# Down products late in a group, a Fourier layer by half of the frequencies, and turns of the identity in TensorE's waits around norms

### What does this kernel compute?

```python
def fourier_mix(h, w):
    B, N, D = h.shape
    hg = h.astype(jnp.float32).reshape(B, N, FOURIER_GROUPS, D // FOURIER_GROUPS)
    f = jnp.fft.fft2(hg, axes=(1, 3), norm='ortho').real.astype(h.dtype).reshape(B, N, D)
    return f @ w
...
    # moe: gates are nonzero for two experts of each token, both in one group of four
    g = jnp.einsum('bnd,edf->bnef', h, w_gate)
    u = jnp.einsum('bnd,edf->bnef', h, w_up)
    a = jax.nn.silu(g) * u * gates[..., None].astype(h.dtype)
    return jnp.einsum('bnef,efd->bnd', a, w_down)
...
    # trunk, in each of the four layers
        h = rms_norm(x, norm1_g[i]) * (1 + sc1) + sh1
        m = ...   # pool_mix, attention or fourier_mix
        x = x + g1 * m
        h = rms_norm(x, norm2_g[i]) * (1 + sc2) + sh2
        x = x + g2 * moe(h, router_w, router_b, moe_w_gate[i], moe_w_up[i], moe_w_down[i])
```

### Which lines change?

1. In a group, the down products of experts 1, 2 and 3 come after the gate-up products of expert 3. The ring's order follows. `act` gets three buffers (in a part of `gb`), and the down products use two banks of PSUM in turn.
2. The Fourier layer takes 65 cosine and 63 sine columns over the tokens instead of 128 and 128, multiplies those by the channel matrices into a cosine part and a sine part, and unfolds the frequencies to all 128 by a product with a constant matrix of ones and minus ones.
3. `keep_busy(n)` puts n transposes of the identity, 128 columns each, into a bank of PSUM that nobody reads: 30 in layer 3 before the second gates, 14 at each of the three ends of a layer's experts.

```diff
@@ -70,7 +70,7 @@
 GROUP_UNITS = [
     (kind, e, h)
-    for block, e in (("gu", 0), ("gu", 1), ("dn", 0), ("gu", 2), ("dn", 1), ("gu", 3), ("dn", 2), ("dn", 3))
+    for block, e in (("gu", 0), ("gu", 1), ("dn", 0), ("gu", 2), ("gu", 3), ("dn", 1), ("dn", 2), ("dn", 3))
     for kind, h in ([("gate", 0), ("up", 0), ("gate", 1), ("up", 1)] if block == "gu" else [("dn", 0), ("dn", 1)])
 ]
 NU = len(GROUP_UNITS)
...
@@ -118,6 +118,10 @@
 B_ADA = B_G
 TURNED_BANKS = [B_T, B_Y, B_G]
+DOWN_BANKS = [B_G, B_Y]
+ACTS = 3
 GATES_W = 2 * GROUP
 TURNED_W = SEQ + GATES_W
...
@@ -176,14 +180,23 @@
     attn[:, 0, :] = np.where(ok, 0.0, MASKED)
     attn[i, 1, (i // GRID_W) * GRID_W + GRID_W - 1 - cq] = 1.0
     four = np.zeros((P, 2 * P + 2 * 512), np.float32)
+    half = SEQ // 2
     wn = 2 * np.pi * np.outer(i, i) / SEQ
-    four[:, 0:P] = np.cos(wn) / np.sqrt(SEQ)
-    four[:, P:2 * P] = -np.sin(wn) / np.sqrt(SEQ)
+    four[:, 0:half + 1] = np.cos(wn[:, 0:half + 1]) / np.sqrt(SEQ)
+    four[:, half + 1:SEQ] = -np.sin(wn[:, 1:half]) / np.sqrt(SEQ)
     c = np.arange(256)
     wc = 2 * np.pi * np.outer(c, c) / 256
     both = np.concatenate([np.cos(wc), np.sin(wc)], axis=1) / 16.0
-    four[:, 2 * P:] = both.reshape(2, P, 512).transpose(1, 0, 2).reshape(P, 1024)
+    four[:, P:P + 1024] = both.reshape(2, P, 512).transpose(1, 0, 2).reshape(P, 1024)
+    n = np.arange(half + 1)
+    four[n, P + 1024 + n] = 1.0
+    n = n[1:half]
+    four[n, P + 1024 + SEQ - n] = 1.0
+    four[half + n, P + 1024 + n] = 1.0
+    four[half + n, P + 1024 + SEQ - n] = -1.0
     return {"k_base": base, "k_pool": pool.reshape(P, 512), "k_attn": attn.reshape(P, 256), "k_four": four}
...
@@ -219,9 +232,11 @@
         rw = sb("rw", [P, DB, 32])
         rb = sb("rb", [P, E])
         gb = sb("gb", [P, NSEQ, D])
         bias = gb.rearrange("p s (h k) -> p (s h) k", k=P)
         y = gb[:, 0, :].rearrange("p (s d) -> p s d", s=NSEQ)
+        acts = gb[:, 1, 0:ACTS * FB * SLOTS].rearrange("p (a j c) -> p a j c", a=ACTS, j=FB)
         g2x = sb("g2x", [P, NSEQ, HALF])
         grow = sb("grow", [P, 2, 512])
         rows = sb("rows", [P, 512])
...
@@ -277,7 +292,7 @@
             onehotT = sb("onehotT", [P, GROUP * NSEQ, TURNED_W], F32R, moe)
             gu = sb("gu", [P, FB, P], F32, moe)
             sg = sb("sg", [P, FB, SLOTS], F32, moe)
-            act = sb("act", [P, FB, SLOTS], F32, moe)
+            sb("moe_end", [P, FB, SLOTS], F32, moe)
         with ExitStack() as moe2:
             sb("moe2_hT", [P, DB, T], F32, moe2)
...
@@ -321,7 +336,8 @@
             sb("fr_hT", [P, DB, T], F32, fr)
             sb("fr_xh", [P, NSEQ, D], F32, fr)
-            fsum = sb("fsum", [P, 2, DB, T], F32, fr)
+            fsum = sb("fsum", [P, DB, T], F32, fr)
+            fpart = sb("fpart", [P, NSEQ, D], F32, fr)
             fT = sb("fT", [P, DB, T], F32, fr)
             sb("fr_experts", [P, 3 * D + 64], F32, fr)
             kfour = sb("kfour", [P, 2 * P + 1024], F32, fr)
...
@@ -441,7 +461,9 @@
         XR_BEFORE = [0, 4, 8, 12]
-        SPECTRUM_BANKS = [6, 7, 4, 5]
+        SUM_BANKS = [0, 1, 2, 0]
+        SPECTRUM_BANKS = [(4, 5), (6, 7)]
+        UNFOLD_BANKS = [1, 2, 4, 6]
         def bank_before(i):
...
                     ins.then_inc(s_f1a, 1)
             def fourier(l):
-                for g in range(4):
+                for g in range(0, 4, 2):
                     ac.wait_ge(s_f2, g + 1)
-                    nc.scalar.activation(fT[:, 2 * g:2 * g + 2, :], ps[:, SPECTRUM_BANKS[g], :].rearrange("p (d t) -> p d t", d=2),
+                    nc.scalar.activation(fpart[HD:P, :, g * 256:(g + 1) * 256],
+                                         ps[HD:P, SPECTRUM_BANKS[g % 2][1], :].rearrange("p (s d) -> p s d", s=NSEQ),
                                          ACT.Copy).then_inc(s_f2a, 1)
+                    ac.wait_ge(s_f2a, g + 1)
+                    nc.scalar.activation(fpart[0:HD + 1, :, g * 256:(g + 1) * 256],
+                                         ps[0:HD + 1, SPECTRUM_BANKS[g % 2][0], :].rearrange("p (s d) -> p s d", s=NSEQ),
+                                         ACT.Copy).then_inc(s_f2a, 1)
+                for g in range(0, 4, 2):
+                    ac.wait_ge(s_f3, g + 1)
+                    nc.scalar.activation(fT[:, 2 * g:2 * g + 2, :], ps[:, UNFOLD_BANKS[g], :].rearrange("p (d t) -> p d t", d=2),
+                                         ACT.Copy).then_inc(s_f3a, 1)
                 gate_rows(l)
                 projected(l)
...
@@ -827,14 +860,15 @@
                     nc.scalar.activation(onehotT[:, 3 * i:3 * i + n, :].rearrange("p e t -> p (e t)"),
                                          ps[:, TURNED_BANKS[i], 0:n * TURNED_W], ACT.Copy).then_inc(s_ohs, 1)
                 silu(0)
-                for e in range(1, GROUP - 1):
-                    copy_gate_up(e)
-                    high_y(e - 1)
-                    silu(e)
-                copy_gate_up(GROUP - 1)
-                silu(GROUP - 1)
-                high_y(GROUP - 2)
-                high_y(GROUP - 1)
+                copy_gate_up(1)
+                high_y(0)
+                silu(1)
+                copy_gate_up(2)
+                silu(2)
+                copy_gate_up(3)
+                silu(3)
+                for e in range(1, GROUP):
+                    high_y(e)
             base = 0
             for l in range(DEPTH):
...
@@ -1089,22 +1123,35 @@
             def token_sums(l):
                 v.wait_ge(s_mod, 3 * l + 1)
-                for b in range(1, DB, 2):
-                    v.wait_ge(s_f1, b + 1)
-                    for s in range(NSEQ):
-                        ins = v.tensor_scalar(fsum[:, :, b, s * SEQ:(s + 1) * SEQ],
-                                              ps[:, b % 3, s * T:(s + 1) * T].rearrange("p (i n) -> p i n", i=2),
-                                              amul[:, l, 0, b, s:s + 1], None, ALU.mult)
+                for j in range(1, 4, 2):
+                    v.wait_ge(s_f1, j + 1)
+                    for b in (2 * j, 2 * j + 1):
+                        for s in range(NSEQ):
+                            at = (b % 2) * T + s * SEQ
+                            ins = v.tensor_scalar(fsum[:, b, s * SEQ:(s + 1) * SEQ], ps[:, SUM_BANKS[j], at:at + SEQ],
+                                                  amul[:, l, 0, b, s:s + 1], None, ALU.mult)
                     ins.then_inc(s_f1d, 1)
-                    if b % 4 == 3:
-                        v.wait_ge(s_f1a, (b + 1) // 2)
-                        v.wait_ge(s_f1d, (b + 1) // 2)
-                        first = fsum[:, 0, b - 3:b + 1, :].rearrange("p b (s n) -> p b s n", s=NSEQ)[:, :, :, 0]
-                        v.scalar_tensor_tensor(first, mods[:, l, b - 3:b + 1, :], SEQ ** 0.5, first, ALU.mult, ALU.add).then_inc(s_f1s, 1)
+                    v.wait_ge(s_f1a, j // 2 + 1)
+                    v.wait_ge(s_f1d, j // 2 + 1)
+                    first = fsum[:, 2 * j - 2:2 * j + 2, :].rearrange("p b (s n) -> p b s n", s=NSEQ)[:, :, :, 0]
+                    v.scalar_tensor_tensor(first, mods[:, l, 2 * j - 2:2 * j + 2, :], SEQ ** 0.5, first, ALU.mult, ALU.add).then_inc(s_f1s, 1)
             def fourier(l):
+                def spectrum(g):
+                    v.wait_ge(s_f2, g + 1)
+                    v.tensor_copy(fpart[HD:P, :, g * 256:(g + 1) * 256],
+                                  ps[HD:P, SPECTRUM_BANKS[g % 2][1], :].rearrange("p (s d) -> p s d", s=NSEQ)).then_inc(s_f2d, 1)
+                    v.wait_ge(s_f2d, g)
+                    v.tensor_copy(fpart[0:HD + 1, :, g * 256:(g + 1) * 256],
+                                  ps[0:HD + 1, SPECTRUM_BANKS[g % 2][0], :].rearrange("p (s d) -> p s d", s=NSEQ)).then_inc(s_f2d, 1)
                 ada_rows(9, l, bases[l])
+                spectrum(1)
                 ada_mods(9)
+                spectrum(3)
+                for g in range(1, 4, 2):
+                    v.wait_ge(s_f3, g + 1)
+                    v.tensor_copy(fT[:, 2 * g:2 * g + 2, :], ps[:, UNFOLD_BANKS[g], :].rearrange("p (d t) -> p d t", d=2)).then_inc(s_f3d, 1)
                 projected(l, "four", 2, (4, 5, 6, 7))
             def low(l, i):
...
@@ -1260,7 +1307,7 @@
                     def product(e):
                         v.wait_ge(s_silu, it4 + (e + 1))
-                        v.tensor_tensor(act[:, :, :], sg[:, :, :],
+                        v.tensor_tensor(acts[:, e % ACTS, :, :], sg[:, :, :],
                                         ps[:, B_T, :].rearrange("p (j c) -> p j c", c=P)[:, :, SLOTS:2 * SLOTS],
                                         ALU.mult).then_inc(s_prod, 1)
...
@@ -1269,7 +1316,7 @@
                         v.wait_ge(s_used, used(EXPERTS_AT[l] + AT_IN_GROUP[("dn", e, 1)], l, it))
                         v.wait_ge(s_y, it8 + (2 * GROUP + 2 * e))
                         for s in range(NSEQ):
-                            v.scalar_tensor_tensor(y[:, s, :], ps[:, B_Y, :], gslot[:, e:e + 1], g2x[:, s, :],
```

(123 more changed lines are left out.)

### Where does the old version spend its time?

How to read it: one execution, slowest core, us unless ns; L and a number is a source line. 1 busy time by engine, 2 the same in 40 slices (tenths; PEclk the granted TensorE clock), 3 DMA queues, 4 the chain that set the end, 5 groups by cost and what they waited for, 6 DMA issues and landing times.

```text
span 1362.2 us, 18042 instructions
## 1 busy us (share of the span) xinstructions
PE 1262.6 (93%) x6561; PEld 577.5 (42%) x6561; DVE 391.1 (29%) x867; ACT 329.9 (24%) x690; POOL 39.3 (3%) x77
## 2 busy tenths in 40 slices
PE   3876999999999998999999898999999889999996
PEld 1433344343657544343443454443443344434432
DVE  1340222222233315132222404322231443222314
ACT  2231122221322223121221313122221351222212
POOL 3010000000000001000000000000000000000000
PEclk9888999999999999999999999999999989999998
DMA  9999999999987899899999988899999998999994
GB/s 374 419 419 420 421 421 420 423 420 422 344 349 303 338 413 402 338 421 420 422 421 422 416 326 342 334 411 420 423 421 422 415 422 323 416 420 423 421 422 187
DMA packets 87259, 535.19 MB, mean 393 GB/s; under 512 B 11192, under 2 KB 13336, under 8 KB 25760
## 3 DMA queue, kind: packets, MB, share of 16 engines
q1 hardware_dynamic: 82336, 527.47, 94.8%
q0 software_dynamic: 3120, 5.23, 1.1%
q10 hardware_dynamic: 1744, 1.73, 0.4%
HBM read 532.26 MB, written 2.12 MB: 392 GB/s over the span
## 4 chain that ended last, share of the span: by engine, by line
PE 80%; DMA 10%; DVE 6%; issue 2%; ACT 2%; SPq 1%; DVEq 0%; ACTq 0%
PE ps L1798 29%; PE ps L1842 14%; DMA ring<-in_moe_w_up_dram 6%; PE ps L1784 5%; PE ps L1346 4%; PE ps L1480 4%; PE ps L1444 4%; PE ps L1854 4%; PE ps L1489 2%; DMA xh<-in_moe_w_up_dram 2%; DMA ring<-in_ada_w_dram 2%; PE ps L1827 2%; PE ps L1416 1%; PE ps L1815 1%; PE ps L1372 1%
## 5 line engine op out<-in xcount | busy, mean ns | idle before, releaser
L1798 PE MATMUL ps<-ring,xg 128*64 128x512 f32 x992 | 456.4, 603 | 23.1 <-DMA ring<-in_moe_w_up_dram 12.1
L1800 PE MATMUL ps<-ring,xg 128*64 128x512 f32 x992 | 454.4, 601 | 0.0
L1798 PEld LDWEIGHTS ps<-ring,xg 128*64 128x64 f32 x992 | 129.0, 138 | 277.1 <-issue 269.4
L1842 PE MATMUL ps<-ring,act 128*64 128x512 f32 x992 | 224.6, 593 | 6.3 <-DVE act L1263 6.1
L1272 DVE SCALAR_TENSOR_TENSOR gb<-ps,gslot,g2x 128x512 f32<-128x512 f32 x128 | 90.2, 747 | 367.5 <-PE ps L1842 367.5
L1842 PEld LDWEIGHTS ps<-ring,act 128*64 128x64 f32 x992 | 73.3, 137 | 142.2 <-issue 127.5
L1800 PEld LDWEIGHTS ps<-ring,xg 128*64 128x64 f32 x992 | 128.4, 137 | 0.0
L821 ACT ACTIVATE y_hi<-gb 128x512 fp32r<-128x512 f32 x128 | 77.2, 626 | 196.3 <-DVE gb L1272 118.0
L1346 PE MATMUL ps<-ring,cact 128*32 128x512 f32 x768 | 94.0, 628 | 7.9 <-ACT cact L616 5.3
L808 ACT ACTIVATE gu<-ps 128x512 f32<-128x512 f32 x64 | 38.3, 598 | 236.5 <-PE ps L1800 236.5
L1281 DVE TENSOR_TENSOR y_lo<-gb,y_hi 128x512 fp32r<-128x512 f32 x128 | 84.5, 690 | 17.5 <-ACT y_hi L821 16.3
(11 more groups left out here) (202 smaller groups left out, 1075.8 us busy)
## 6 DMA issues: line engine op xcount, KB each, us to landing
ring<-in_moe_w_up_dram SPq DMA_DIRECT2D x124, 1024.0 KB, 17.5
ring<-in_moe_w_gate_dram SPq DMA_DIRECT2D x124, 1024.0 KB, 15.9
ring<-in_moe_w_down_dram SPq DMA_DIRECT2D x124, 1024.0 KB, 17.5
ring<-in_ada_w_dram SPq DMA_DIRECT2D x96, 1024.0 KB, 18.3
ring<-in_attn_wqkv_dram SPq DMA_DIRECT2D x12, 1024.0 KB, 15.9
spare<-in_moe_w_gate_dram SPq DMA_DIRECT2D x4, 1024.0 KB, 19.2
xh<-in_moe_w_up_dram SPq DMA_DIRECT2D x4, 1024.0 KB, 10.7
hT<-in_moe_w_down_dram SPq DMA_DIRECT2D x4, 1024.0 KB, 12.8
```

The costliest lines, as they stand in the source:

```text
L1798: mg = pe.matmul(ps[0:SLOTS, B_GU, :], xg[:, b, e, :], wg[:, i * F:(i + 1) * F], start=(b == 0), stop=(b == DB - 1))
L1800: mu = pe.matmul(ps[SLOTS:P, B_GU, :], xg[:, b, e, :], wu[:, i * F:(i + 1) * F], start=(b == 0), stop=(b == DB - 1))
L1842: mm = pe.matmul(ps[r * SLOTS:(r + 1) * SLOTS, B_Y, :], act[:, j, :], w[:, i * D + r * HALF:i * D + (r + 1) * HALF], start=(j == 0), stop= ...
```

### What were the times without the change?

| What | Value |
|---|---|
| Time, median of 3 runs (range) | 1362.21 us (1361.52 to 1365.13) |
| The profiled execution's own time | 1364.43 us |
| Its span | 1362.2 us |
| PE busy | 1262.6 us (93%) |
| PE weight loads, beside the products | 577.5 us (42%) |
| DVE busy | 391.1 us (29%) |
| ACT busy | 329.9 us (24%) |
| Read from HBM | 532.26 MB, 392 GB/s over the span |
| The chain that ended last | PE 80%, DMA 10%, DVE 6% |
| DMA rate in most 34 us slices of the experts' stretches | 420 to 423 GB/s |
| DMA rate in the slices around the mixers of layers 1, 2 and 3 | 303 to 349 GB/s |
| Mean granted clock of TensorE | 0.976 |

### Faster or slower?

Run time stayed within half a per cent, down by 0.31%.

| | Median | Runs | Ratio to before, 95% interval |
|---|---|---|---|
| before | 1362.21 us | 5, 1358.01 to 1365.13 | |
| after | 1356.56 us | 5, 1354.35 to 1357.97 | 0.9969 [0.9955, 0.9982] |

The change makes the kernel faster by 0.31%. The ratio is 4.2 us of 1362 us (2.5 to 6.1 us); the medians differ by 5.65 us. The two profiled executions differ by more, 1362.2 against 1352.5 us of span. So sizes are taken here from ratios, and only the place of a loss or a gain from the marks of the traces.

What follows compares the result with a forecast made beforehand. Weight stream (experts' groups) and TensorE (around mixers) bound the kernel in turn. 1.5 (waits) + 5 (14 turns) + 3.7 (30 turns) - 1 (Fourier) + 5 (order) = 14 us, 12 taken: 1350 us, range 1344 to 1357 us.

Steps and rivals of the forecast that it cites:

- the order of the down products: At layer ends last gate-up unit arrives six, not four, units before stream's end: 1.3 us at four ends, 5 us.
- Waits inside the groups: In the experts' groups, 6.1 us of waits for act, worth 1 to 2 us as most goes to the stream.
- The 14 turns: At three boundaries, filling enough of each wait to avoid half-speed transposes saves 1.7 us each, 5 us.
- The 30 turns in layer 3: 30 turns, 3.5 us, fit into the 4.09 us wait and save about 3.7 us in the products behind.
- The Fourier layer: In the Fourier layer, sums save about 4 us, 1.7 us counted as clock; unfolding adds 3.5 us; net 1 us lost.
- The stall of layer 3 as a cap: In layer 3's window the stall that can be given back is small, 7.4 us, so 12 of 14 us taken.

Runs made afterwards that it cites:

- the first four experiments: Changed kernel without turns (ratio 0.9996), with the old order (0.9962), with a combine between gate-up products (0.9941); kernel before with the new order alone (0.9981).

### Why was the prediction wrong?

The prediction was 1350 us, 12 us faster; measured were 1356.56 us, and 4.2 us by the ratio. The direction was right, but the gain was put about three times too large. The time lay inside the range of 1344 to 1357 us by luck: by the ratio it is 1358.0 us, and the median came out lower.

**The main cause of the gain** is that the turns of the identity keep TensorE at 2.4 GHz through its waits around the norms. At half speed, 1.2 GHz, the products behind such a wait had taken up to twice as long: 3.78 us for the four behind the longest wait, 1.98 us with the turns in it. Put alone into the kernel before, the turns gave a ratio of 0.9972 [0.9959, 0.9984], 3.8 us, where the whole change gave 0.9969, 4.2 us. Taken out of the changed kernel, they left 0.9996 [0.9985, 1.0007], nothing that can be measured.

**The step that failed most: the order of the down products, put at 5 us.** The prediction said that less work would stand behind the last unit of each layer, 1.3 us at each of four ends. The last groups did become shorter, from 60.4 us in the mean to 58.4 us. But the order lengthened every other group from 54.8 to 55.4 us, so the first three of a layer went from 163.4 to 165.3 us, and the sums are 223.8 and 223.7 us. With the old order put back and the rest kept, the kernel took 1355.84 us, as fast as the changed one. Put alone into the kernel before, the order did gain 2.6 us (1.1 to 4.1 us, ratio 0.9981), half of what was forecast. Why it helps there and not beside the turns is not shown; its trace has two stretches around the norms where the clock did not fall as it did in the kernel before, 1.6 us in the Fourier layer's sums for one. Two things had been missed. `gate_up(3, 0)` straight behind `gate_up(2, 1)` waits for ACT's copy of the one bank they share, 0.77 us in each group, 12.3 us in all, twice the 6.1 us of waits for `act` that went. And the two microseconds that the last group gives back are the two that the three groups ahead of it lost. A layer can't end before its last units have landed: with a combine put between the gate-up products, so that the new wait goes, the three groups of layers 1 and 2 fell to 163.7 and 163.0 us, but the last one rose to 59.7 and 60.4 us, and the sum was 223.4 us in both. Only in layer 3 did it fall, to 222.0 us. Only layer 0, where the stream runs without a stall from the start, ends perhaps 1.3 us sooner (342.2 against 343.5 us, means of three and of four kernels, whose values just meet: 341.7 to 342.8 us and 342.7 to 344.0 us).

**Waits inside the groups, put at 1 to 2 us of 6.1 us.** The 6.1 us went, but as the 12.3 us came in their place this term brought nothing. The rule behind it, that time saved within the groups is mostly handed to the stream, was right. With the new wait of 12.3 us taken away by putting a combine in between, 8.5 us came back as waits for units, and the kernel gained 2.2 us by the medians and 3.8 us by the ratios, with intervals that overlap. The reason is that the stream needs 59.7 us for a group's 24 units (25.17 MB at 421.5 GB/s) and TensorE 54.8 us.

**The 14 turns, put at 1.7 us at three boundaries, 5 us.** The clock part held: 16 transposes no longer run at half speed. The 1.7 us was the difference between 3.62 and 1.97 us, and the second number was read at another norm, where the transposes fill four different PSUM banks. Here the last four transposes go to the first bank again and, at full speed, wait until ACT has copied it: 1.53 us, a wait of 0.79 us, 0.66 us, so 2.98 us, 0.5 us less than the 3.46 us at layer 1 and 0.6 us less than the 3.62 us at layer 3. At layer 1 the changed kernel keeps not even that: TensorE then waits 1.08 us for a unit (198.8 us to the first gather before, 198.9 us after); with the old order and the turns 0.5 us is kept (198.3 us). At layer 3 the next wait for DVE takes back 0.2 to 0.3 us. Only in the Fourier layer, where 32 records follow that no copy holds up, does the clock pay in full: 8.70 us to 7.14 us with the turns alone, 1.6 us. Together about 2 us instead of 5 us.

**The 30 turns in layer 3, put at 3.7 us.** Somewhat less: from the four products behind the turns to the first gather 18.7 us before, 15.5 us with the thirty alone, so 3.2 us, and 16.2 us in the changed kernel, so 2.5 us. There a new stretch at half speed (8 transposes in 1.97 us) follows the last norm of that layer; part of it is hidden, as TensorE's wait for DVE's router chain shrinks from 1.1 to 0.2 us. The prediction counted eight small records behind the four products; in truth twenty ran at half speed, 4.7 us where full speed is 2.6 us, and longer waits for DVE took 0.7 us back. So near a hit as 3.7 to 3.2 us was partly two errors against each other. By times the thirty alone gave 1.4 us, within -0.4 and +3.1 us, with a first gather at half speed in the trace that cost 1.6 us again.

**The Fourier layer, put at 1 us lost beside the clock.** From the end of the last combine to the first gate product it takes 31.4 us with the old layer at full speed (turns alone, and order alone) and 32.1 to 32.3 us with the new one. In the kernel with the combine in between, waits for units in this stretch hide the comparison. So 0.7 to 0.9 us are lost: sums 3.3 us shorter, unfolding 3.7 us more, 0.3 us more of a wait. This step held.

**The stall of layer 3 as a cap.** The prediction feared that the stall of the stream behind layer 3's mixer could not give back more than it has, 7.4 us in a window of 20 us. That window went from 265 to 344 GB/s and was not used up; the cap did not bind.

The sum by marks is about 3 us (30 turns), 2 us (14 turns), 0.8 us lost (Fourier) and 0 to 1 us (order): 4 to 5 us, beside 4.2 us measured. By times alone it is 3.8 us with the turns alone and 0.5 us (-1.0 to +2.0 us) with the order and the Fourier layer without them.

### What carries over to other kernels?

Where a trace shows half-speed products behind TensorE's waits, here behind waits of 1.67 to 4.09 us, harmless work in the waits is worth the half-speed time, but only as far as what comes behind isn't held up by copies out of PSUM or by late loads: look at the first wait behind the slow stretch, and whether the clock falls a little later instead. Where two limits take turns, give each saving to the stretch it lies in, and ask of a reordering what stood between two users of one PSUM bank. And before a gain is built on two traces, look how much of their difference stands in stretches that vary from one execution to the next.

### What did the runs show of the hardware?

The fall of the clock after a wait is not certain. At the same place and after the same wait of 2.40 us, the 16 transposes ahead of layer 3 ran at half speed in the kernel before (3.62 us) and at full speed with the thirty turns alone (12 of them in 1.53 us). With the order alone 2.28 us there passed without a fall. After 4.09 us it fell in all three kernels that have that wait (3.77 to 3.78 us for four products). Behind a wait of 2.02 to 2.03 us ahead of layer 3's router it fell in four of the six kernels that have it. The shortest wait with a fall right behind was 1.67 us, at layer 1 with the order alone (16 transposes in 3.51 us; a wait of 0.53 us stood shortly ahead of it), and a wait of 1.78 us in the Fourier layer of the same kernel passed without one. In layer 3 with the thirty turns alone the first gather ran at half speed although the wait ahead of it was 1.08 us, followed by small products at full speed.

The durations keep to two levels: 0.59 to 0.64 us and 1.06 us for nearly all of the same products, 1.09 and 1.97 us for the same 8 transposes (the last with a part at full speed). The few products between, as one of 0.91 us at 1331.61 us in the kernel before, stand where the clock has just changed. That is 2.4 and 1.2 GHz. The Trainium skill, page "TensorE: Matmul & The Clock Gate", section "What's actually happening", says the same, that the granted share has two levels and none between; these rows agree.

Executions of one kernel spread more than the effects studied here: before took 1356.53 to 1364.84 us in the 25 runs beside the first four experiments. Differences of 2 us needed the intervals, and one of them, that of the thirty turns, stayed inside its own.
